# First groups of four stages made in two parts, one input tile moved behind the first queries, and an order of the program drawn from forty rehearsals

**Profile.** One profiled execution on the slowest core, in us unless ns is written; L12 is line 12 of the kernel. 1 busy time (PEld: TensorE's weight loads), 2 busy tenths in 40 slices (PEclk: granted clock), 3 DMA queues, 4 the chain that ended last, 5 costly groups with the idle time before them and its releaser, 6 DMA issues.

```text
span 2241.1 us, 58509 instructions; the slowest of 8 cores (2227.9 to 2241.1 us)
## 1 busy us (share of the span) xinstructions
PE 2150.5 (96%) x22096; PEld 1283.4 (57%) x22096; DVE 1554.1 (69%) x2326; ACT 1345.0 (60%) x1670; POOL 378.9 (17%) x287
## 2 busy tenths in 40 slices
PE   8888898998999999999999999999999999999997
PEld 4534454444544865467644774467545854477677
DVE  5586658666777577766778677766787577766663
ACT  6678767744685466645685457645675468545531
POOL 2342235232410033000410031001210031001000
PEclk9999999999999999999999999999999999999999
DMA  9987997989833685357824675356634773467345
GB/s 285 290 265 213 275 315 258 321 266 326 265 114 132 225 286 172 119 171 235 283 90 150 206 246 171 123 179 222 232 107 139 236 263 102 136 207 260 137 153 179
DMA packets 137697, 468.10 MB, mean 209 GB/s; under 512 B 16336, under 2 KB 27728, under 8 KB 135760
## 3 DMA queue, kind: packets, MB, share of 16 engines
q1 hardware_dynamic: 137424, 464.36, 63.8%
HBM read 393.53 MB, written 70.78 MB: 207 GB/s over the span
## 4 chain that ended last, share of the span: by engine, by line
PE 77%; DMA 12%; ACT 3%; DVE 3%; issue 2%; SPq 1%; POOL 1%; DVEq 0%; ACTq 0%; POOLq 0%
PE ps L953 65%; DMA mixed<-wst 6%; PE ps L959 5%; PE ps L963 5%; ACT p_all L1363 2%; PE ps L951 2%; DMA wsc<-w_all 1%; DMA h_all<-xT 1%; DMA n_all<-n1d 1%; DMA mixed<-xT 1%; DMA pdd<-p_all 1%; DMA w_all<-wsc 1%; DVE hb_all L1448 0%; DVE w_all L1637 0%; ACT w_all L1351 0%
## 5 line engine op out<-in xcount | busy, mean ns | idle before, releaser
L953 PE MATMUL ps<-hb_all,w_all 128*64 128x512 bf16 x5832 | 663.8, 380 | 3.6 <-ACT r_all L1298 1.5
L1363 ACT ACTIVATE p_all<-ps 128x2048 bf16<-128x2048 f32 x256 | 479.3, 1872 | 276.2 <-PE ps L959 262.1
L953 PEld LDWEIGHTS ps<-hb_all,w_all 128*64 128x64 bf16 x5832 | 345.6, 110 | 290.0 <-issue 9.5
L1420 ACT ACTIVATE hid<-rl_all 128x512 bf16<-128x512 f32 x256 | 158.9, 627 | 190.7 <-DVE rl_all L1574 189.4
L1505 DVE TENSOR_TENSOR accb<-p_all 128x1024 bf16<-128x1024 bf16 x224 | 159.8, 713 | 154.3 <-ACT p_all L1363 151.9
L953 PE MATMUL ps<-hid,w_all 128*64 128x256 bf16 (+1 forms) x4144 | 265.4, 287 | 1.0 <-ACT hid L1310 0.7
L953 PEld LDWEIGHTS ps<-hid,w_all 128*64 128x64 bf16 x4144 | 229.1, 110 | 36.0 <-issue 1.9
L953 PE MATMUL ps<-mixed,w_all 128*64 128x256 bf16 (+1 forms) x3456 | 243.5, 296 | 3.7 <-DVE h_all L1608 3.7
L1511 DVE TENSOR_TENSOR acc<-acc,accb 128x1024 f32<-128x1024 f32 x192 | 239.5, 1247 | 10.5 <-DVE accb L1505 0.5
L953 PE MATMUL ps<-x_all,w_all 128*64 128x512 bf16 (+1 forms) x2160 | 235.1, 367 | 8.9 <-DVE w_all L1493 3.1
L953 PEld LDWEIGHTS ps<-mixed,w_all 128*64 128x64 bf16 x3456 | 197.7, 110 | 43.7 <-issue 6.7
(11 more groups left out here) (136 smaller groups left out, 2497.5 us busy)
## 6 DMA issues: line engine op xcount, KB each, us to landing
w_all<-wsc SPq DMA_DIRECT2D x509, 512.0 KB, 4.5
mixed<-wst SPq DMA_DIRECT2D x138, 512.0 KB, 12.1
wsc<-w_all SPq DMA_DIRECT2D x81, 512.0 KB, 12.8
h_all<-xT SPq DMA_DIRECT2D x40, 512.0 KB, 7.7
outT<-h_all SPq DMA_DIRECT2D x32, 512.0 KB, 7.6
n_all<-n1d SPq DMA_DIRECT2D x7, 1024.0 KB, 9.1
hid<-xT SPq DMA_DIRECT2D x12, 512.0 KB, 9.5
mixed<-n1d SPq DMA_DIRECT2D x6, 1024.0 KB, 8.4
```

The costliest lines, as they stand in the source:

```text
L953: ins = self.pe.matmul(out[k:k + 64], lhsT=w[:, k:k + 64], rhs=x, start=start, stop=stop, skip_group_check=True, tile_position=(0, k))
L1363: act.activation(out=m.probs(v).rearrange("p (a n) -> p a n", n=512), in_=ps[:, 0:4, :], func=AF.Exp, scale=0.125).then_inc(S["probs"], 1)
L1420: act.activation(out=m.hq(j % 16, 2 * (j // 16), 2), in_=m.rl(n), func=AF.Square).then_inc(S["square"], 1)
```

**Timings so far.**

- time, median of 3 runs: 2256.16 us (2253.89 to 2586.37)
- profiled execution, its own time: 2242.93 us
- its span (slowest core; the others 2227.9 to 2240.2): 2241.1 us
- TensorE busy: 2150.5 us (96%)
- VectorE busy: 1554.1 us (69%)
- ScalarE busy: 1345.0 us (60%)
- GpSimd busy: 378.9 us (17%)
- DMA: 468.10 MB, mean 209 GB/s
- granted clock of TensorE, by core: 0.992 to 0.996

**Task.**

```python
def reference(x, mem, ...):                      # x (16, 2048, 1024), mem (16, 256, 1024), float32
    h = x
    n1 = rmsnorm(h, g_mix)
    q, k, v, u, gates = split(n1 @ w_in, [512, 128, 128, 512, 2048])
    q, k = rope(rmsnorm(q, g_q)), rope(rmsnorm(k, g_k))          # 8 query heads, 2 key heads of 64
    a = softmax_attention(q, k, v) @ w_attn_up
    p = (per_group(multiscale_pool(u), pool_w) * pool_scale) @ w_pool_up   # windows 2, 4, 8, 16
    g_a, g_p = split(sigmoid(gates + b_gate), 2)
    h = h + (g_a * a + g_p * p) @ w_out
    # cross-attention into 256 memory tokens, 4 heads of 256
    n2, mn = rmsnorm(h, g_cross), rmsnorm(mem, g_mem)
    xk, xv = split(mn @ w_xkv, 2)
    h = h + softmax_attention(n2 @ w_xq, xk, xv) @ w_xo
    n3 = rmsnorm(h, g_ffn)
    h = h + square(relu(n3 @ w_ff1)) @ w_ff2                      # 1024 -> 4096 -> 1024
    return rmsnorm(h, g_final)
```

**Change tried.** The first two groups of wo, sc and f1 are cut like those of xo: products 0 to 5 of both groups, then products 6 and 7 of both; the first part holds its bank of PSUM. In the two "quick" halves the loop is turned, so that both column halves use an input as soon as it is mixed. Tile 4, the first of the second sequence, is prepared among the first four visits instead of ahead of them; its pooled rows lie in another buffer, so that the first exponential waits for the stores of tile 3 alone. Gate 1 comes ahead of the first parts of xo. The lead times of several operations (LATER) are other ones, a step may be taken early (EAGER), and 36 further rehearsals, each with random shifts of the priority of some kinds of operation from the best layout so far, compete with the first four; the one that the rehearsal calls shortest is taken. In the diff, "..." marks what is left out: the same edit repeated for sc, xo and f1, and bookkeeping.

```diff
+PARTS = {"woA": ("wo", 0, 6), "woB": ("wo", 6, 8), "scA": ("sc", 0, 6), "scB": ("sc", 6, 8), "xoA": ("xo", 0, 6), "xoB": ("xo", 6, 8),
+         "f1A": ("f1", 0, 6), "f1B": ("f1", 6, 8)}
 COST = dict(key=8 * MM, vu=2.2, pool=1.2, q=8 * MM, bd=MM, visit=1.06, gate=16 * MM, up=8 * MM, wo=8 * MM, sc=8 * MM, xn=MM, xo=8 * MM,
-            xoA=6 * MM, xoB=2 * MM, f1=8 * MM, plain=32 * MM, quick=32 * MH, foldp=MM, proj=8 * MM, folda=4 * MH, foldb=2 * MM)
+            f1=8 * MM, plain=32 * MM, quick=32 * MH, foldp=MM, proj=8 * MM, folda=4 * MH, foldb=2 * MM)
 def cost(what, a):
     if what == "stat":
         return 8 * MM if a[0] == "tile" and a[1] < 5 or a[0] == "mem" else MM
+    if what in PARTS:
+        return (PARTS[what][2] - PARTS[what][1]) * MM
     return COST[what]
+def whole(what):
+    return PARTS[what][0] if what in PARTS else what
+def split(what, b, n):
+    if what not in SPLIT:
+        return [], [(what, b, j) for j in range(n)]
+    return [(what + "A", b, 0), (what + "A", b, 1)], [(what + "B", b, 0), (what + "B", b, 1)] + [(what, b, j) for j in range(2, n)]
...
-LATER = dict(pair=5.0, acc=5.0, mix=6.0, z=-6.0, x_exp=-6.0, both=-6.0, sq_add=-10.0, final=6.0, gate_s=2.0, rc=-3.0)
+LATER = dict(pair=5.0, acc=5.0, mix=6.0, z=-6.0, x_exp=-6.0, both=-6.0, sq_add=-10.0, final=6.0, gate_s=2.0, rc=-3.0, h_add=-5.0, h_round=-6.0,
+             sq=-4.0, x_sum=-5.0, up_a=-5.0, up_p=-5.0, x_norm=-6.0, x_rc=-6.0, rstd=-10.0)
 LATE = 6
 FIRST = ("act", "act", "act", "act", "act", "act")
 CASTS = ("pool", "pool", "act")
-VISITS = ((1, 0, 4, 10, 22), (4, 0, 8, 12, 20))
+SPLIT = ("wo", "sc", "xo", "f1")
+MID = 1
+PLAIN_ROUNDS, ROUNDS, SEED = 4, 40, 1
+STIRRED = ("pair h_add h_round x_sum up_a up_p gate_e gate_s z x_exp both x_rc x_norm rstd relu square mix ff2 rc o exp turn_a turn_b turn_c "
+           "turn_sq turn_r evict v_copy u_copy n1 pd_a pd_b final").split()
+OPEN = 4
+F2_END = (0.85, 0.95)
+EAGER = dict(stat=-6.0, xn=-4.0)
+VISITS = ((1, 0, 6, 10, 22), (4, 0, 8, 12, 20))
 def products():
     out = [("stat", "tile", 0)]
-    for ti in range(5):
-        out += [("key", ti)] + ([("pool", ti - 1, 1)] if ti else []) + ([("pool", 3, 2)] if ti == 4 else [])
-        out += ([("stat", "tile", ti + 1)] if ti < 4 else []) + [("vu", ti, 0), ("vu", ti, 1)]
+    for ti in range(4):
+        out += [("key", ti)] + ([("pool", ti - 1, 1)] if ti else []) + [("stat", "tile", ti + 1), ("vu", ti, 0), ("vu", ti, 1)]
         out += [("vu", ti, 2), ("pool", ti, 0), ("vu", ti, 3)]
-    out += [("q", 0, 0), ("pool", 4, 1), ("q", 0, 1), ("q", 0, 2), ("q", 0, 3)]
+    out += [("q", 0, 0), ("pool", 3, 1), ("q", 0, 1), ("pool", 3, 2), ("q", 0, 2), ("q", 0, 3)]
+    tile = [("key", 4), ("vu", 4, 0), ("vu", 4, 1), ("stat", "mem", 0), ("pool", 4, 0), ("vu", 4, 2), ("vu", 4, 3), ("pool", 4, 1)]
     visits = {b: [("visit", b, k) for k in range(34)] for b in range(NB)}
     fold = [("foldp", i, gr) for i in range(2) for gr in range(4)] + [("proj", 0, j) for j in range(8)] + [("gate", 0, 0), ("gate", 0, 1)]
     fold += [("folda", h, c) for h in range(4) for c in range(8)] + [("gate", 0, 2), ("gate", 0, 3)]
     fold += [("proj", 1, j) for j in range(8)] + [("foldb", h, i, nh) for h in range(4) for i in range(4) for nh in range(2)]
     v = visits[0]
-    out += v[:2] + [("stat", "mem", 0)] + v[2:4] + spread(fold, v[4:], 0.0, 1.0)
+    out += spread(tile, v[:OPEN], 0.2, 1.0) + spread(fold, v[OPEN:], 0.0, 1.0)
     for b in range(NB):
         nxt = b + 1 < NB
         lead = 4 if b == 0 else 2
@@ -122,7 +147,7 @@
             up.append(("up", b, j))
         qs = [("q", b + 1, c) for c in range(4)] if nxt else []
         v = visits[b + 1] if nxt else []
-        wo = [("wo", b, j) for j in range(8)]
+        wo = sum(split("wo", b, 8), [])
...
-        sc = ([("gate", b + 1, 0)] if nxt else []) + spread([("sc", b, i) for i in range(8)], sc_q, 0.0, 0.6)
-        xo = [("xoB", b, 0), ("xoB", b, 1)] + [("xo", b, j) for j in range(2, 8)]
-        mid = [("xoA", b, 0), ("xoA", b, 1)] + ([("gate", b + 1, 1)] if nxt else [])
+        sc = ([("gate", b + 1, 0)] if nxt else []) + spread(sum(split("sc", b, 8), []), sc_q, 0.0, 0.6)
+        mid, xo = split("xo", b, 8)
+        gate = [("gate", b + 1, 1)] if nxt else []
+        mid = mid + gate if MID == 0 else gate + mid if MID == 1 else mid[:1] + gate + mid[1:]
         out += spread(sc, v[k1:k3], 0.2, 0.9) + v[k3:k3 + 1] + mid + spread(xo, v[k3 + 1:k4], 0.0, 0.8) + v[k4:k4 + 1]
-        out += spread([("f1", b, p) for p in range(32)], v[k4 + 1:k5], 0.1, 0.95) + v[k5:k5 + 1]
+        out += spread(sum(split("f1", b, 32), []), v[k4 + 1:k5], 0.1, 0.95) + v[k5:k5 + 1]
         if b == 0:
             f2 = [("plain", b, 2 * jj + o) for jj in range(4) for o in range(2)]
         else:
             f2 = [("quick", b, i) for i in range(14)]
-        out += spread(f2, v[k5 + 1:], 0.08, 0.95)
+        out += spread(f2, v[k5 + 1:], 0.08, F2_END[b > 0])
     return out
...
-        self.when, self.groups = {}, []
+        self.when, self.groups, self.shift = {}, [], {}
         self.place_groups()
-        laid = []
-        for _ in range(ROUNDS):
-            times = [(g, g.t0, g.t1) for g in self.groups]
-            known = self.when
+        rng = np.random.default_rng(SEED)
+        best = None
+        for k in range(ROUNDS):
+            if k >= PLAIN_ROUNDS:
+                _, before, after, shift = best
+                times, self.when = after if k % 2 else before
+                self.shift = dict(shift)
+                for kind in STIRRED:
+                    if rng.random() < 0.3:
+                        self.shift[(k // 2 % 3, kind)] = self.shift.get((k // 2 % 3, kind), 0.0) + rng.normal() * 2.5
+                self.groups = [g for g, _, _ in times]
...
+        t += LATER.get(what, 0.0)
+        kind = "pair" if what == "acc" else what
+        if kind in STIRRED:
+            t = self.latest[(eng, kind)] = max(t + self.shift.get((self.part, kind), 0.0), self.latest.get((eng, kind), -1e3) + 1e-4)
+        self.todo[eng].append((t, what, a))
...
-                ready[("wo", a[0], 0)] = t + 2.5
+                ready[("woA" if "wo" in SPLIT else "wo", a[0], 0)] = t + 1.0
...
-            elif w in ("wo", "sc", "xo"):
-                take(g.t0, g.t1 + 1.2, (dict(wo="hw", sc="zz", xo="hx")[w], 8 * a[0] + a[1] + 1))
-            elif w == "xoA":
-                take(g.t0, g.t1 + 7.5, ("hx", 8 * a[0] + a[1] + 1))
-                held[a] = g.banks[0]
-                kept.add(g.banks[0])
-            elif w == "xoB":
-                g.banks.append(held[a])
+            elif w in PARTS and PARTS[w][1]:
+                g.banks.append(held[whole(w), a[1]])
                 kept.discard(g.banks[0])
+                free[g.banks[0]] = (g.t1 + 1.2, free[g.banks[0]][1])
+                del held[whole(w), a[1]]
+            elif whole(w) in ("wo", "sc", "xo", "f1"):
+                read, n = dict(wo=("hw", 8), sc=("zz", 8), xo=("hx", 8), f1=("rl", 32))[whole(w)]
+                take(g.t0, g.t1 + (7.5 if w in PARTS else 1.2), (read, n * a[0] + a[1] + 1))
+                if w in PARTS:
+                    held[whole(w), a[1]] = g.banks[0]
+                    kept.add(g.banks[0])
...
-        t = self.p_all if ti < 5 else self.mixed
+        t = self.p_all if ti < 4 else self.rl_all[:, 0:1024].bitcast(BF16) if ti == 4 else self.mixed
...
+        _, first, end = PARTS.get(g.what, (w, 0, 8))
...
         elif w == "wo":
             b, j = a
-            bank_free(0)
+            if first == 0:
+                bank_free(0)
             weights(u[0], j % 2)
-            for kc in range(8):
+            for kc in range(first, end):
                 q.wait_ge(*x_sum_done(8 * b + kc))
                 ins = ar.mul(bank[0], m.w(u[0], j % 2 * 1024 + kc * 128, 128), m.x_tile(kc), kc == 0, kc == 7)
-            ins.then_inc(S["wo"], 1)
+            if end == 8:
+                ins.then_inc(S["wo"], 1)
...
-            for k in range(2):
-                for i in range(16):
+            for i in range(16):
+                q.wait_ge("mix", 48 * (b - 1) + 3 * i + 3)
+                for k in range(2):
                     weights(u[k], i // 8)
-                    q.wait_ge("mix", 48 * (b - 1) + 3 * i + 3)
...
-                    q.wait_ge("pd_stored%d" % k, 16 * ((window_base(5) + 1 - k) // 2))
+                    q.wait_ge("pd_stored%d" % k, 16 * ((window_base(4) + 1 - k) // 2))
...
+            if n < 3:
+                for k2 in range(2):
+                    q.wait_ge("pd_stored%d" % k2, 16 * ((window_base(5) + 1 - k2) // 2))
             dve.tensor_tensor(out=m.rl(n), in0=ps[:, k, :], in1=m.r(i), op=ALU.mult).then_inc(S["zz"], 1)
...
-            self.now = Step(x, x.t0 if self.name == "pe" else x[0], self.name)
+            self.now = Step(x, x.t0 + EAGER.get(x.what, 0.0) if self.name == "pe" else x[0], self.name)
```

(108 more changed lines are left out.)

**Effect.** New time over old: 0.9863, so faster.

The changed kernel took 2224.98 us (median of 4 runs, 2220.57 to 2226.22). Its ratio to the kernel before is 0.9863, with a 95% interval of 0.9839 to 0.9888: 25 to 36 us of 2256, a gain clear of noise and inside the 2% band. Some executions are longer, by up to some 380 us, with the cores of one or both dies at a lower granted clock, and the times and ratios from here on leave them out. The profiled execution took 2225.05 us, its slowest core (core 0) 2223.5 us.

The account below looks back on a forecast made before the run. The prediction took TensorE to bound the kernel where the change acts. It summed about 10 us (start), 14 (cuts and quick loop) and 3 (order) to 27 us, less 3 for model errors, giving 2232 us, range 2209 to 2256.

Parts of the forecast that it names:

- The frame: Whole kernel: only TensorE's idle time, 90.6 us, and products with ones, 110.9 us, can be won; some 200 us together.
- The start: First exponential waits for tile 4's pooled stores; moving tile 4 behind the first visits removes that wait, gaining 8 to 12 us.
- the weights would take a part of it back: At the start, DMA is at 0.97 and 0.86 of its share, so later weights reduce the gain from moving tile 4.
- The cuts: At the joins, cut wo, sc and f1 save perhaps 0.4 us each, 24 times; 13 to 15 us with the quick loop.
- 12 products against 7: At the joins, a first group can do 12 products instead of 7 before it needs the last input.
- The turned quick loop: At the quick joins, the turned loop saves perhaps 0.7 us, 7 times; 13 to 15 us with the cuts.
- Much of it at the end: Much of the 13 to 15 us from cuts and quick loop comes at the end, where no visits fill gaps.
- most of what can be won into the first 420 us and the last block: Of some 200 us of idle time and products with ones, most lies in the first 420 us and the last block.
- The order: Order from the rehearsals: worth perhaps 3 us more, since a middle block leaves only 3.55 us idle.
- The risk named for the other side: Order fits model, not chip: late VectorE work or held banks add 3 us per block; first gain lost to DMA, 2270 us.

**Why the total came out close and most of its terms did not.**

The forecast was 2232 us, a gain of some 10 us at the start, 14 from the cuts and the turned quick loop and 3 from the order, less 3; measured were 2225 us, a ratio of 0.9863 (0.9839 to 0.9888). The frame held: TensorE bounds the kernel, the useful products are the same, and only its idle time and the products with ones can be won. Idle time fell by 24.3 us on the slowest core, from 90.6 to 66.3 us, and fillers by 15.2 us. The useful products took more in return, 2061.5 us of busy time instead of 2039.6 us, at a mean granted clock of 0.982 on that core instead of 0.996. So its span fell by 17.6 us only, and the mean of the eight cores by some 23.5 us.

**The main cause.** The time came from the joins of the middle blocks: from the fourth block to the seventh, the way from one landmark (the sum of squares ahead of the MLP) to the next took 241.6 us before and 235.4 us after, 18.8 of 23.5 us in all. The fillers and the idle time of a middle block fell from 9.2 to 2.9 us on core 0, which is all of it. Before, TensorE ran fillers and waited 2.3 us where wo (the output projection) begins and 2.5 us where f1 (the first matrix of the MLP) begins; after, neither is there. Two parts of the change clear these waits, and each stands in for much of the other. At wo both are seen: the last input came 1.1 us behind the products ahead instead of 3.4, and with the old priorities, where it still came 3.2 us behind them, products of the cut groups filled 2.54 us of that. Without the cuts a middle block took 236.5 us, without the new priorities 236.7 us, and only with cuts, priorities and random rehearsals all taken back 241.0 us, the whole then being at a ratio of 0.9973 (0.9958 to 0.9987). So the cuts, with the random rehearsals, are worth 4.3 us a middle block where the new priorities are missing, and 1.1 us where they are kept. The place of gate 1, ahead of the first parts of xo, has its share beside them: put back alone, it cost 2.2 us a middle block and 12.1 us in all (ratio 0.9921, 0.9903 to 0.9939).

**The start: 8 to 12 us forecast, 3 to 7 measured.** The step that failed is the reading of the 6.63 us of fillers ahead of the first visits as a cost of tile 4 that would vanish with it. In the changed kernel the first exponential did start at 124.77 us instead of 129.08 us on core 0, but the next one at 139.94 us instead of 134.30 us. From 112.57 us on, TensorE ran the products of the tile that had been taken from ahead of the visits: the work had changed places. The fillers had changed places with it (core 0, after):

```profile
128.94 3.33 PE L995 MATMUL ps<-ones_bf 128*128 128x512 bf16 x12
...
138.98 3.06 PE L997 MATMUL ps<-ones_bf 128*64 128x512 bf16 x22
```

Up to the second landmark the mean of the cores fell from 663.1 to 660.0 us, or from 662.6 to 657.8 us over cores 2 to 7, whose clock held. With the tile put back ahead of the visits the whole grew by 3.1 us in the profiled pair and by 5.7 us in the mean of the timed executions; at the first landmark cores 2 to 7 lost 7 us. The forecast did say that the weights would take a part of it back; what share they, the clock (see below) and the moved fillers took was not told apart.

**The cuts: 24 times 0.4 us forecast, 1.3 to 2.7 us measured.** Counting 12 products against 7 was right for a join looked at alone. What was missed is that the earlier turn of x_sum, h_add and h_round shortens the same waits from the other side. A wait can be won only once, so with everything else kept the cuts were worth 1.1 us a middle block, 1.3 us in all in the profiled pair and 2.7 us in the mean of the timed executions. Nor did the cuts carry the gain by themselves: added to the kernel before they gave 2.1 us a middle block, the start took 15.9 us longer, and the ratio was 1.0020 (1.0004 to 1.0036).

**The turned quick loop: 0.7 us seven times forecast, nothing in a middle block.** Ten fillers (1.25 us) and a wait of 0.60 us stand at this join before and after, and at the last one 20 fillers (2.35 us) on both sides. They stand ahead of the first product, which needs the first mixed input in either loop. In the last block the first 64 matmuls behind it took 3.49 us instead of 3.73 us to the start of the next group, so 0.24 us is all that it won there.

**"Much of it at the end": 1.7 us.** The way from the last landmark but one to the last sum of squares of the output took 321.8 us, after 323.5 us. The forecast put most of what can be won into the first 420 us and the last block. In the profile before, some 79 of the 201.5 us of fillers and idle time on core 0 lay between 420 and 1980 us, and most of the gain was made there.

**The order: 3 us forecast for the rehearsals, nothing for the gate and the priorities.** The 36 random rehearsals gave nothing (with only 4 the ratio was 0.9865, 0.9842 to 0.9889). The gate's place was worth 12 us beside the rest. It was in the diff, and the forecast gave it no price, because a middle block showed just 3.55 us of idle time; the fillers of the same block, some 5.6 us, belonged in that count. Errors of opposite sign met in the total: the start, the cuts and the quick loop were too high, gate and priorities too low. That the total came so close is in this sense luck.

The risk named for the other side, an order that fits the model and not the chip, did not come in the changed kernel. Nor is it what made the start longer when the cuts were added to the kernel before: the fillers that the program laid there by its own rehearsal grew from 14.1 to 26.7 us (core 0, 140 to 400 us), so the model had seen those waits.

**The open sums of the cuts.** A group made in two parts leaves its sum open in a bank while another group runs. The Trainium skill, "PSUM — Partial Sum Buffer", section "PSUM: the matmul accumulator", says that one matmul writes to no more than one bank, and warns of two open sums that share a bank and a quadrant. No run here opens two sums in one bank. The program keeps held banks out of the choice for other groups, which costs it one bank for each open part. The waits left in a middle block of the changed kernel, 0.60 and 0.61 us, stood there before as well, so they show no price of that.

**What stays open.** Taking back both cuts and priorities while keeping forty rehearsals was not run, so it isn't known whether the random search could have found the gain without them. Nor is it known why the cuts alone made the start longer. The parts that stayed in every run, the smaller allowances for wo, sc and f1 above all, have no price of their own: with cuts, priorities and random rehearsals taken back, they, the gate, the tile and the turned loop left a middle block 0.7 us shorter than before.

The ratio asks for 25 to 36 us, and the profiled pair shows 17.6 us on the slowest core and 23.5 us in the mean of the cores. Other executions explain a good part of this: the profiled execution of the kernel before was a short one. Its cores took 2236.0 us in the mean, while in 17 other executions of that kernel they took 2234.5 to 2245.7 us, 2240.2 on average; the changed kernel's took 2210.0 to 2212.4 us in four, 2210.8 on average (the profiled one 2212.4). That is 29.4 us, and the sections above place 23.5 of it.

**What to carry to other kernels.**

Count fillers and idle time together, join by join, and ask of each part of a change which of these waits it clears: two parts that clear the same one don't add up, and taking back one at a time then shows neither. Undo them together before calling either idle. Cut the run at landmarks common to both kernels and average over cores, so that a gain of 6 us a block isn't hidden under a start that differs by 10 us from core to core.

**What the hardware showed that was not expected.**

In the changed kernel TensorE's granted clock fell at the start, most on cores 0 and 1. The windows of core 0, after (columns: busy time of TensorE, its weight loads, VectorE, ScalarE and GpSimd, granted clock, DMA share, GB/s):

```profile
50.00:56.00 6.00, 4.82 (x45) 3.19 (x43) 3.40 (x4) 1.83 (x7) 4.57 (x4) 1.00 1.04 220
56.00:60.00 4.00, 0.92 (x3) 0.50 (x4) 0.69 (x1) 2.35 (x6) 0.00 (x0) 0.90 1.05 359
60.00:64.00 4.00, 4.00 (x19) 1.99 (x17) 0.00 (x0) 1.16 (x3) 0.00 (x0) 0.68 1.03 339
...
112.00:140.00 28.00, 27.41 (x139) 13.83 (x141) 19.02 (x26) 14.58 (x29) 16.68 (x13) 0.75 0.64 199
```

Ahead of the fall the engine had waited 4.26 us for ScalarE. Its granted clock was then 0.68 of full speed from 60 to 64 us, a mixture of the two levels, 1.2 and 2.4 GHz. From 112 to 140 us it was 0.75, with TensorE busy 27.41 of 28 us; in the kernel before it was 1.00 there, with 22.43 us busy. Core 6 of the same execution had 0.97 and its span was 2201.6 us, that of core 0 2223.5 us. The first landmark came at 396.0 us on core 0 and between 382.1 and 396.0 us over the cores, where before it was 382.8 to 387.9 us. Over the whole run cores 0 and 1 had a mean granted clock of 0.982. In two of the three other executions of this kernel one pair of neighbouring cores (2 and 3, 4 and 5) had 0.982 to 0.984 as well; all the other cores had 0.992 to 0.997. No timed execution of the kernels with other layouts has such a pair. In the one execution without such a pair the slowest core took 2219.0 us, in the three others 2223.4 to 2224.7.

The Trainium skill, "TensorE: Matmul & The Clock Gate", section "Part 1: The HAM clock gate (the "warmup" mystery)", says that the gate is set by how busy the array has lately been. The fall behind the wait of 4.26 us agrees with it. The 0.75 beside 27.41 of 28 us busy doesn't follow from the busy time that the profile shows, and what kept the clock low there, and why a pair of cores falls together, was not tested.
